# Three rings of weight blocks: raw ring from 32 to 24, rings of halves from 20 to 24

## The edit

Both sizes are constants. All positions in the rings, and both rules for when a slot is free (`freed_by`), follow from them. Room taken by the three rings together is 72 blocks before and after. The limit of twelve transfers under way (`LANDINGS`) stays.

```diff
-RAW_BLOCKS = 32
-SPLIT_BLOCKS = 20
+RAW_BLOCKS = 24
+SPLIT_BLOCKS = 24
 LANDINGS = 12
```

## The program it belongs to

```python
D_MODEL, SEQ, D_FF = 1024, 1024, 4096
def reference(x, norm_mix_g, w_in, conv_w, pool_w, pool_scale, w_out,
              norm_mlp_g, w_ff1, w_ff2, norm_final_g):
    for l in range(DEPTH):                      # DEPTH = 1
        xn = rmsnorm(x, norm_mix_g[l])
        proj = jnp.einsum('bsd,de->bse', xn, w_in[l])          # 1024 x 2048
        h, gate_b, gate_c, v = ...                             # 512 columns each
        y_conv = short_gated_conv(h, gate_b, gate_c, conv_w[l])
        y_pool = multiscale_causal_pool(v, pool_w[l], pool_scale[l])
        y = jnp.concatenate([y_conv, y_pool], axis=-1)
        x = x + jnp.einsum('bse,ed->bsd', y, w_out[l])         # 1024 x 1024
        xn = rmsnorm(x, norm_mlp_g[l])
        hid = jnp.square(jax.nn.relu(jnp.einsum('bsd,df->bsf', xn, w_ff1[l])))
        x = x + jnp.einsum('bsf,fd->bsd', hid, w_ff2[l])
    return rmsnorm(x, norm_final_g)
```

## The kernel as it stood

| what | value |
|---|---|
| time, median of 3 runs | 160.23 us (160.19 to 160.67) |
| profiled execution: its own time | 160.48 us |
| profiled execution: span of its slowest core | 158.6 us |
| PE (TensorE) busy | 148.9 us, 94% |
| DVE (VectorE) busy | 127.8 us, 81% |
| ACT (ScalarE) busy | 116.7 us, 74% |
| queue of the weights | 47.35 MB, 89.0% of 16 DMA engines' span |

### Profiler output for the unedited kernel

The page is one execution under the profiler, slowest core; times in us unless marked ns, Lnnn a source line. Parts: engine busy times, 40 slices in busy tenths (PEclk is TensorE's granted clock), DMA queues, the critical chain, the costliest instruction groups (busy, mean ns, idle before and its releaser), DMA issues.

```text
span 158.6 us, 2607 instructions; the slowest of 8 cores (157.4 to 158.6 us)
## 1 busy us (share of the span) xinstructions
PE 148.9 (94%) x710; PEld 122.1 (77%) x710; DVE 127.8 (81%) x154; ACT 116.7 (74%) x151; POOL 11.8 (7%) x26
## 2 busy tenths in 40 slices
PE   6989989999999999999999999999999999999930
PEld 6758856888878888788888888888888888889820
DVE  0657476978888989999996996999896689999852
ACT  3377258699798929598789959797786899797331
POOL 4384006000000000000000000000000000000020
PEclk9999999999999999999999999999999999999997
DMA  5899999999999999999999999999999999992003
GB/s 145 222 301 333 328 319 352 345 347 329 353 333 341 351 355 331 351 351 331 335 312 353 333 331 314 327 353 314 351 335 331 353 354 329 333 343 101 0 0 132
DMA packets 8077, 47.77 MB, mean 301 GB/s; under 512 B 896, under 2 KB 1280, under 8 KB 3968
## 3 DMA queue, kind: packets, MB, share of 16 engines
q1 hardware_dynamic: 7920, 47.35, 89.0%
q10 hardware_dynamic: 144, 0.26, 0.4%
HBM read 47.09 MB, written 0.52 MB: 300 GB/s over the span
## 4 chain that ended last, share of the span: by engine, by line
PE 80%; DMA 9%; DVE 3%; SPq 3%; ACT 2%; issue 1%; DVEq 0%; ACTq 0%
PE bank L804 67%; DMA raw<-weights 9%; PE bank L819 3%; PE bank L861 3%; SPq L344 2%; PE bank L852 2%; PE bank L855 2%; ACT w_hi L427 1%; DVE x_rows L615 1%; DVE w_lo L544 1%; SPq L352 1%; PE bank L888 1%; PE bank L897 1%; PE bank L886 1%; PE bank L917 1%
## 5 line engine op out<-in xcount | busy, mean ns | idle before, releaser
L544 DVE TENSOR_TENSOR w_lo<-raw,w_hi 128x1024 fp32r<-128x1024 f32 (+2 forms) x79 | 103.1, 1344 | 17.2 <-ACT w_hi L427 16.4
L427 ACT ACTIVATE w_hi<-raw 128x1024 fp32r<-128x1024 f32 (+2 forms) x79 | 87.3, 1149 | 15.2 <-DMA raw<-weights 12.8
L804 PE MATMUL bank<-w_hi,xt_hi 128*128 128x512 f32 x104 | 32.9, 406 | 0.9 <-ACT w_hi L427 0.9
L804 PE MATMUL bank<-w_lo,xt_hi 128*128 128x512 f32 x104 | 31.9, 396 | 0.7 <-DVE w_lo L544 0.6
L804 PE MATMUL bank<-w_hi,xt_lo 128*128 128x512 f32 x104 | 31.3, 391 | 0.0
L804 PEld LDWEIGHTS bank<-w_lo,xt_hi 128*128 128x128 f32 x104 | 19.1, 188 | 6.8 <-issue 3.0
L804 PEld LDWEIGHTS bank<-w_hi,xt_lo 128*128 128x128 f32 x104 | 19.5, 188 | 4.3
L804 PEld LDWEIGHTS bank<-w_hi,xt_hi 128*128 128x128 f32 x104 | 18.6, 190 | 5.0 <-issue 1.9
L804 PE MATMUL bank<-w_lo,left_hi 128*128 128x512 f32 x64 | 19.4, 391 | 0.0
L804 PE MATMUL bank<-w_hi,left_hi 128*128 128x512 f32 x64 | 19.3, 392 | 0.0
L804 PE MATMUL bank<-w_hi,left_lo 128*128 128x512 f32 x64 | 19.2, 392 | 0.0
(11 more groups left out here) (105 smaller groups left out, 106.0 us busy)
## 6 DMA issues: line engine op xcount, KB each, us to landing
raw<-weights SPq DMA_DIRECT2D x27, 1024.0 KB, 19.6
raw<-weights SPq DMA_DIRECT2D x4, 2048.0 KB, 15.4
raw<-weights SPq DMA_DIRECT2D x12, 512.0 KB, 20.1
raw<-weights SPq DMA_DIRECT2D x1, 1536.0 KB, 17.4
raw<-weights SPq DMA_DIRECT2D x5, 256.0 KB, 7.6
raw<-head SPq DMA_DIRECT2D x1, 480.0 KB, 3.7
pool_map_head_sb<-pool_map_head SPq DMA_DIRECT2D x1, 320.0 KB, 17.6
raw<-x_t_rest SPq DMA_DIRECT2D x1, 256.0 KB, 8.4
```

The costliest lines, as they stand in the source:

```text
L427: nc.scalar.activation(w_hi[:, in_split(n)], raw[:, in_raw(n, n + 1)], ACT.Copy).then_inc(w_hi_ready, 1)
L544: nc.vector.tensor_tensor(w_lo[:, in_split(n)], raw[:, in_raw(n, n + 1)], w_hi[:, in_split(n)].bitcast(F32), ALU.subtract).then_inc(w_lo_r ...
L804: done = nc.tensor.matmul(target(p), stationary, moving, start=first and i == 0, stop=last and i == 3 * p.nk - 1)
```

## A guess before measuring

TensorE was taken as the bounding chain from about 25 to 151.7 us, with transfers close behind. Most delay being absorbed, 160.2 + 0.2 us gave 160.4 us, range 159.7 to 162.2.

## Timing with the edit

Run time went up by 1.5%.

The kernel after the change takes 162.97 us (median of 5, 162.19 to 163.53) against 160.23 us before, a ratio of 1.0147 (95% interval 1.0117 to 1.0177): slower by 1.5%. (The medians alone differ by 2.74 us, 1.7%.) In some executions of these kernels several cores show a lower granted clock and the time is longer (176.5 us beside 160.4 us for the kernel before); the ratios leave these out, and a first run of the last experiment, 174.09 us beside 174.45 us, fell wholly into them and is not used.

The account below looks back on a forecast made before the run.

Parts of the forecast that it names:

- The larger rings of halves: ScalarE's waits for a free slot there, 0.4 us off the path; gain put at 0.0 to 0.3 us.
- The fall of the time to landing: Issue to landing of weight transfers: about 6 us less, to 13.5 us for 1 MB and 9.3 us for 2 MB.
- The dry spell around the long transfers: Around 65 to 80 us, at four long transfers: some DMA engines run dry, 0 to 2 us in sum.
- the other side: Long transfers wait for all eight blocks, queue dry 3 to 4 us, about 162.2 us; slower by over 0.3%: chance 0.38.
- about 3 us of queue stay ahead of it: DMA queue at a 2 MB transfer: 9.3 us to landing, 6.2 us for itself; on average engines stay fed.
- most of it is absorbed: Transfer delay meets about 1.5 to 2 us of slack before the final products; net 0.2 us, no change.

Follow-up runs that it names:

- the last experiment: Four 2 MB transfers moved to blocks 112 to 143 in the kernel before (raw ring 32, halves 20): 166.34 us against 162.27 us, ratio 1.0278.

## Review

### Why the prediction was wrong

The forecast was 160.4 us, no change, with a range up to 162.2 us; measured were 162.97 us against 160.23 us before, a ratio of 1.0147.

**The main cause.** With a raw ring of 24 blocks, a 2 MB transfer of eight can be issued only when the splitting is within 16 blocks of the last block issued. The splitting wasn't: VectorE, busy with the mixer's work and waiting 0.8 us for TensorE in it, took only eight blocks' low halves between 46.3 and 55.5 us. The four transfers of blocks 64 to 95 therefore went out 4.6 to 8.7 us later, the DMA engines ran partly dry, and each core moved 297 in place of 340 GB/s between 55 and 80 us. With 1 MB transfers in their place and both new rings the kernel took 160.64 us beside 160.44 us for the kernel before. With 1 MB transfers held back until eight blocks were free, it took 162.55 us. That pair shows late issue to be the main cause; the 0.4 us that are left to 162.97 us may be the late landing of a large transfer (nothing of it can be split before all of it is in), which was not separated. The Trainium skill ("DMA: Bandwidth & Descriptors", section "Anatomy of one DMA — SWDGE (gpsimd) path") says that DMA engines do not wait on semaphores, the issuing sequencer does, and the engines just consume their queues. The trace agrees: SyncE issues at 55.59 us, 0.08 us after the last low half that it needs (55.51 us), while the share of busy engines is 0.81 from 55 to 60 us.

**What held.** TensorE bounds the kernel and had no wait to give back. The larger rings of halves brought nothing that shows: the raw ring of 24 alone took 162.67 us (ratio 1.0108, interval 1.0024 to 1.0193), not distinguishable from the whole change. The fall of the time to landing was right for 1 MB transfers (13.7 us measured, 13.5 forecast) and too large for 2 MB ones (11.7 us against 9.3). The dry spell around the long transfers was foreseen, and its strong form, 3 to 4 us without transfers because a long one waits for all its eight blocks, was named as the other side, with 162.2 us. That is in the main what happened.

**The step that failed first: "about 3 us of queue stay ahead of it", so 0 to 2 us of dry engines.** This took the median time to landing of four transfers, subtracted 6 us for the smaller ring and 6.2 us for the transfer itself, and read the rest as queue. It is not all queue: the first 2 MB transfer of the changed kernel was issued with at most two blocks (1.5 us) ahead of it and landed 10.7 us later, by the trace of the slowest core, 3 us more than 1.5 + 6.2. So the 3 us that the forecast took for a reserve were none. What counts is the thinnest moment, and that is found from the release times: at 55 us 62 of the 64 issued blocks had been moved. The term of 0 to 2 us of dry engines measured 43 GB/s over 25 us, about 3.2 us of transfer. It also began at 55 us, not 65: the prediction looked where VectorE was busiest (its 19.7 of 20 us are those of 60 to 80 us), and the engine was late because of the 9 us before, in which it did other work and waited for TensorE.

**The step that failed next: "most of it is absorbed", with 1.5 to 2 us of room read at the end of the kernel.** The delay meets TensorE long before. The room there was even larger: at blocks 88 and 89 the low halves lay 2.9 us ahead of their use in the kernel before. But VectorE now started on them 4.8 us later, 5.4 us against this core's own lead of 0.56 us, and 5.4 less 2.9 is about the 2.6 us that TensorE had lost by 92 us, of 3.3 us in all. So it was not the room that was mis-sized but the delay of one transfer, put at 0 to 2 us. Nothing could win it back, since TensorE ran almost without a pause from there to the end, as it did before.

**The third: the slowest core sets the time.** In the profiled executions the spans of the cores lay between 157.4 and 158.6 us before and between 157.9 and 161.2 us after. The last products of one core began 0.8 us earlier than before, those of another 3.6 us later; counted from 60 us on, the first lost 0.2 us and the second 3.3 us. The traces show what tells them apart. The last of the four 2 MB transfers was issued at 73.5 to 74.0 us in all cores, but the last of its 16 engines was done at 85.6 us in the first core and at 89.4 us in the second; the other six lie between, at 86.7 to 87.7 us, and lost 1.2 to 2.3 us. Why the engines of one core drift further apart was not tried. The forecast reckoned with one core and no such spread.

### What to carry to other kernels

Judge a ring by its size less one transfer, and compare that with how far the freeing engine lags at its worst moment. Here 24 less 8 left 16 blocks, and in the worst 9 us that was used up, while 24 less 4 held. The time from issue to landing does not tell how much queue stands ahead; the release times do. Shrink the ring and the transfers together, or keep both. A large transfer has a second price, by the traces its late hand-over, and belongs where many finished blocks are in hand: at blocks 64 to 95 with the ring of 32 it cost nothing (the kernel took 160.44 us with it and 160.62 us without), at blocks 112 to 143 it cost 2.8% in the same ring (166.34 against 162.27 us).

### What the runs showed that was not expected

- Dry spells lower the rate by more than the share of busy engines. Over 55 to 80 us the share fell from 1.00 to 0.91 to 0.94 (cores), while the rate fell by 13%. From 75 to 80 us the shares were back at 0.99 to 1.03, yet the eight cores moved 292 to 311 GB/s, mean 304, against 315 to 344, mean 326, before. Why a busy engine moved less was not tried.
- A wait of 3.2 us of TensorE was followed by a lower clock. With 2 MB transfers at blocks 112 to 143 and the ring of 32, the granted clock of the slowest core was 1.00 until 105 us, 0.77 from 105 to 110 and 0.55 from 110 to 115 us, that is near the level of 1.2 GHz in place of 2.4, and 14 matmuls are counted in the second of these windows, where 26 are in the next. Three other cores of that run, with waits of 2.4 to 3.2 us, show a fall too; the four with waits of 1.4 us at most stayed at 1.00. In the changed kernel itself the waits were 0.7 us at most, and the clock stayed at 1.00 around them.
- The same late issues showed at another place when the transfers were 1 MB each and held back: in the slowest core TensorE's first marked wait came at 107.8 us, where the changed kernel's were at 83 to 92 us. Where TensorE waits tells when the slack ran out, not where it was spent.
